# Order of the gated-linear-attention steps in a two-layer streaming encoder: decays, readings and gated product placed elsewhere

### What is the reference?

```python
# per layer: h = rmsnorm(x); q, k, v, r, fz, B, C, x_in, g_A, g_B = split(h @ W_in)
log_a = log_sigmoid(fz @ w_fg2 + b_fg) / 16          # decay of each key channel
# 4 heads of 128 key and 256 value channels; chunks of 64 frames
cum     = cumsum(log_a, within chunk)
kd      = k * exp(cum_end - cum)
gamma   = exp(cum_end)                               # whole-chunk decay
def step(state, (q_i, kd_i, v_i, g_i)):
    state = g_i * state + kd_i^T v_i                 # "key-value products"
    o_i   = q_i state                                # "readings": every frame reads its chunk's END state
    return state, o_i
o  = o * rsqrt(mean(o*o over 256) + 1e-6) * gla_norm_g
o  = o * silu(r)                                     # "gated product"
ya = o @ w_oa
yb = (B * conv3(C * x_in)) @ w_ob
x += (sigmoid(g_A) * ya + sigmoid(g_B) * yb) @ w_o
x += (silu(h2 @ W_gate) * (h2 @ W_up)) @ W_down      # h2 = rmsnorm(x), hidden width 2816
# after both layers: final rmsnorm
```

### What does the change do?

`g_C` is cut in two: the gated product becomes a function of its own, `g_N`. The tables of where the steps stand are written anew. `u_gam` moves from ahead of `rest` to behind its unit 0, directly ahead of the first `g_U`. The readings of slice ts-1 stand directly ahead of the first `g_U` of slice ts, its gated product one numbered unit later, and its `g_T` behind unit `ts * step + 5`. The second `g_U` of a slice stands three numbered units behind the first (two before, in all tiles but the first). The last slice has its readings behind unit `3 * step + 6`, its gated product one unit later and its `g_T` behind the last unit of `rest`.

```diff
--- before.py
+++ after.py
@@ -590,9 +590,14 @@
                 kk = act.do(A.activation(out=rs2[ri][:, :], in_=ss[ri][:, :], func=AF.Ln, scale=1.0 / 256, bias=epsb[:, 0:1]))
                 act.after(kk)
                 kk = act.do(A.activation(out=rs2[ri][:, :], in_=rs2[ri][:, :], func=AF.Exp, scale=-0.5))
+                loc["rs2"] = kk
+
+
+            def g_N(ts):
+                ri = ts % 2
                 for hh in range(4):
                     hp = hh // 2
-                    dve.after(kk, *loc["grs"][ts], st["ogtok_used"][ri])
+                    dve.after(loc["rs2"], *loc["grs"][ts], st["ogtok_used"][ri])
                     ko = dve.do(V.scalar_tensor_tensor(out=ogtok[ri][:, hh * 256:(hh + 1) * 256],
                                                        in0=pb[BO[hp]][:, (hh % 2) * 256:(hh % 2 + 1) * 256],
                                                        scalar=rs2[ri][:, hh:hh + 1], in1=grs_v[:, ts, hh * 256:(hh + 1) * 256],
@@ -748,7 +753,6 @@
                 if i == 0 and ts == 0:
                     add(0, None, lambda: split_gate_weights(1))
                     add(0, None, make_ident16)
-            add(2, None, u_gam)
             rest = [("r%d" % hf, lambda hf=hf, ts=ts: u_r(hf, ts)) for hf in range(2) for ts in range(NTS)]
             for cc in range(8):
                 n = "c%d" % cc
@@ -759,16 +763,22 @@
             for n in range(2 * ahead):
                 rest.insert(13 + 4 * n, ("m%d" % (n // 2), lambda n=n: u_gate(n // 2, n % 2)))
             gla = {}
-            for ts in range(NTS) if i == 0 else ():
-                gla[ts * 9] = [(2, lambda ts=ts: g_U(ts, 0))]
-                gla[ts * 9 + 3] = [(2, lambda ts=ts: g_U(ts, 1))]
-                gla[ts * 9 + 6] = [(4, lambda ts=ts: g_C(ts))]
-                gla[ts * 9 + 10] = [(3, lambda ts=ts: g_T(ts))]
-            for ts in range(NTS) if i > 0 else ():
-                gla[ts * 7] = [(2, lambda ts=ts: g_U(ts, 0))]
-                gla[ts * 7 + 2] = [(2, lambda ts=ts: g_U(ts, 1))]
-                gla[ts * 7 + 5] = [(4, lambda ts=ts: g_C(ts))]
-                gla[ts * 7 + 10] = [(3, lambda ts=ts: g_T(ts))]
+            at = lambda n, c, fn: gla.setdefault(n, []).append((c, fn))
+            step = 9 if i == 0 else 7
+            at(0, 2, u_gam)
+            for ts in range(NTS):
+                if ts > 0:
+                    at(ts * step, 4, lambda ts=ts: g_C(ts - 1))
+                at(ts * step, 2, lambda ts=ts: g_U(ts, 0))
+                if ts > 0:
+                    at(ts * step + 1, 0, lambda ts=ts: g_N(ts - 1))
+                at(ts * step + 3, 2, lambda ts=ts: g_U(ts, 1))
+                if ts > 0:
+                    at(ts * step + 5, 3, lambda ts=ts: g_T(ts - 1))
+            last_c = 3 * step + 6
+            at(last_c, 4, lambda: g_C(3))
+            at(last_c + 1, 0, lambda: g_N(3))
+            at(len(rest) - 1, 3, lambda: g_T(3))
             for n, (blk, fn) in enumerate(rest):
                 add(8, blk, fn)
                 if n == 8 and i + 1 < NL:
```

### What did one profiled run look like?

How to read it: one execution, slowest core, us unless ns; L and a number is a source line. 1 busy time by engine, 2 the same in 40 slices (tenths; PEclk the granted TensorE clock), 3 DMA queues, 4 the chain that set the end, 5 groups by cost and what they waited for, 6 DMA issues and landing times.

```text
span 4596.2 us, 65436 instructions; the slowest of 8 cores (4584.7 to 4596.2 us)
## 1 busy us (share of the span) xinstructions
PE 4505.3 (98%) x21437; PEld 2052.7 (45%) x21866; DVE 2436.7 (53%) x4442; ACT 2015.5 (44%) x3979; POOL 104.2 (2%) x198
## 2 busy tenths in 40 slices
PE   7899999999999999999999999999999999999999
PEld 3344444444444444444444444444444444444444
DVE  5554464635646355463553646546465564645644
ACT  4444443444434444344443445434454444544433
POOL 0000000000000000000000000000000000000000
PEclk9999999999999999999999999999999999999999
DMA  9988877565554444444788897776654444444443
GB/s 193 169 189 187 201 208 207 161 184 187 167 172 156 154 171 148 168 157 147 192 183 195 189 189 203 188 192 184 175 190 159 166 166 153 166 143 159 143 157 137
DMA packets 133226, 799.15 MB, mean 174 GB/s; under 512 B 13600, under 2 KB 16032, under 8 KB 68640
## 3 DMA queue, kind: packets, MB, share of 16 engines
q1 hardware_dynamic: 89872, 529.30, 33.1%
q0 software_dynamic: 27936, 181.81, 23.5%
q10 hardware_dynamic: 15088, 83.83, 4.5%
HBM read 862.12 MB, written 114.29 MB: 212 GB/s over the span
## 4 chain that ended last, share of the span: by engine, by line
PE 92%; ACT 2%; DVE 2%; issue 2%; DMA 1%; ACTq 0%; DVEq 0%; SPq 0%; POOLq 0%
PE pb L295 62%; PE pb L847 13%; PE pb L818 13%; PE pb L480 1%; PE pb L546 1%; ACT sb_sqj L586 1%; PE pb L453 1%; PE pb L576 1%; PE pb L608 1%; ACT sb_sg L364 1%; ACT sb_sg L362 1%; DVE sb_ogtok L596 0%; PE pb L498 0%; DMA sb_wsl<-w 0%; PE pb L467 0%
## 5 line engine op out<-in xcount | busy, mean ns | idle before, releaser
L295 PE MATMUL pb<-sb_h,sb_wsl 128*128 128x512 bf16 x8277 | 1908.2, 379 | 25.9 <-DVE sb_hid L369 7.7
L295 PEld LDWEIGHTS pb<-sb_h,sb_wsl 128*128 128x128 bf16 x8448 | 814.4, 98 | 1006.7 <-issue 58.0
L369 DVE TENSOR_TENSOR sb_sg<-pb,sb_sg 128x512 f32<-128x512 f32 x608 | 416.5, 690 | 953.0 <-ACT sb_sg L366 733.3
L362 ACT ACTIVATE sb_sg<-pb 128x512 f32<-128x512 f32 x736 | 434.7, 591 | 1103.5 <-PE pb L295 629.6
L818 PE MATMUL pb<-sb_h,sb_wsl 128*128 128x512 bf16 x2754 | 658.9, 379 | 5.3 <-issue 1.3
L847 PE MATMUL pb<-sb_hid,sb_wsl 128*128 128x512 bf16 (+1 forms) x2832 | 623.6, 372 | 3.8
L295 PE MATMUL pb<-sb_wsl,sb_h 128*128 128x512 bf16 x2498 | 593.6, 381 | 7.4 <-ACT sb_sg L366 2.0
L364 ACT ACTIVATE sb_sg<-sb_sg 128x512 f32<-128x512 f32 x736 | 463.5, 630 | 70.5 <-ACT sb_sg L362 3.8
L366 ACT ACTIVATE sb_sg<-sb_sg 128x512 f32<-128x512 f32 x736 | 463.4, 630 | 68.6 <-ACT sb_sg L364 1.5
L847 PEld LDWEIGHTS pb<-sb_hid,sb_wsl 128*128 128x128 bf16 x2904 | 284.2, 98 | 324.1
L818 PEld LDWEIGHTS pb<-sb_h,sb_wsl 128*128 128x128 bf16 x2816 | 270.4, 98 | 334.7 <-issue 20.3
(11 more groups left out here) (85 smaller groups left out, 2665.8 us busy)
## 6 DMA issues: line engine op xcount, KB each, us to landing
sb_wsl<-scr SPq DMA_DIRECT2D x310, 1024.0 KB, 5.4
sb_wsl<-w POOLq DMA_DIRECT2D x122, 1024.0 KB, 11.1
sb_wsl<-scr SPq DMA_DIRECT2D x98, 768.0 KB, 5.4
sb_wsl<-scr SPq DMA_DIRECT2D x86, 704.0 KB, 4.1
scr<-sb_wsl ACTq DMA_DIRECT2D x54, 1024.0 KB, 11.2
sb_wsl<-w POOLq DMA_DIRECT2D x42, 704.0 KB, 8.3
sb_wsl<-w POOLq DMA_DIRECT2D x30, 768.0 KB, 11.5
xs<-sb_xT SPq DMA_DIRECT2D x8, 2048.0 KB, 12.5
```

The costliest lines, as they stand in the source:

```text
L295: ins = P.matmul(out, a, b, start=(j == 0), stop=(j == n - 1))
L362: k = act.do(A.activation(out=buf[:], in_=pb[b][:, :], func=AF.Exp, scale=-1.0))
L369: return V.tensor_tensor(out=out, in0=a, in1=b, op=ALU.mult)
```

### How fast was the old version?

| | |
|---|---|
| times of the kernel before, two runs | 4593.57 and 4900.65 us (median 4747.11) |
| the profiled execution: its own time, its span | 4597.36 us, 4596.2 us |
| spans of the eight cores in it | 4584.7 to 4596.2 us |
| mean granted TensorE clock of each core | 0.998 to 0.999 |
| busy: PE, VectorE, ScalarE | 4505.3 us (98%), 2436.7 us (53%), 2015.5 us (44%) |
| chain that ended last | PE 92%, ACT 2%, DVE 2%, issue 2%, DMA 1% |

### What was predicted before the run?

The prediction took TensorE to bound the kernel wherever the change acts. From 4593.57 us it summed -6 (lead-ins), -3 (state-update wait) and +2 (bank wait), rounded to 4587 us, range 4566 to 4610 us.

### What happened to the run time?

The kernel needs nearly the same time, 0.23% less.

| | before | after |
|---|---|---|
| median of all runs | 4595.86 us (22 runs) | 4581.46 us (23 runs) |
| lowest run | 4592.70 us | 4578.34 us |
| ratio after to before | | 0.9977, 95% interval 0.9967 to 0.9988 |
| the profiled execution: own time, span | 4597.36 us, 4596.2 us | 4602.55 us, 4601.3 us |
| spans of the cores | 4584.7 to 4596.2 us | 4568.2 to 4601.3 us |

The kernel became faster by 0.23%, about 10.6 us. That is within the 2% of "same", but clear of the measurement's uncertainty. The 18 runs of after that the ratio rests on include three of about 4602 us, the profiled one among them, in which some cores had a granted clock of 0.991 or 0.992; the medians of the runs behind the ratio, 4594.4 and 4581.0 us, are 13.4 us apart.

What follows compares the result with a forecast made beforehand.

Steps and rivals of the forecast that it cites:

- No matmul is added or removed, so only the seams and the small waits can change: TensorE from 1000 to 4500 us: only seams between units and small waits, 7.7 us and 3.6 us, can change.
- Four lead-ins less per tile: TensorE, readings and turned decays directly ahead of key-value products: 64 lead-ins less in 16 tiles, about 6 us.
- The wait for the state update: TensorE, second key-value product of a slice a unit later: takes most of the 3.6 us wait, -3 in the sum.
- The third slice's transposes and the last readings: Last slice's readings follow the third slice's transposes by one unit only: 2 us of waiting for their bank allowed.
- The later gated product: VectorE loses up to 89.1 us of waiting for the root; TensorE gains at most part of 7.7 us.
- The way to the other side: VectorE's state updates and gated product hold four banks; TensorE loses 1.73 us per slice, 111 us: 4705 us; little weight.

### Why was the prediction right, and where it was mis-sized?

The prediction said 4587 us, 6.6 us less than before, with a range from 4566 to 4610 us; the median is 4581.46 us and the ratio 0.9977 (0.9967 to 0.9988), about 10.6 us less, or 13.4 us by the medians of the runs behind the ratio. Direction and class were right, but the size was short by two fifths to a half, and 0.96 of the chances lay on a class 2% wide to either side, which so small a change could hardly leave. The parts of the sum were off both ways: the lead-ins were put too high and the stalls too low.

The main cause of the gain is that TensorE, the bound engine, stalls less. The span of the core that is compared here fell from 4585.4 to 4571.0 us, 14.4 us. About 4 us of it are lead-ins, the 0.09 to 0.10 us that a block of small matmuls starts late behind a full group: 166 are left of 208. The other 10 us or so are stalls, and they left for a different reason in each half of the span:

- In the second half, because VectorE no longer stands idle at the gated product, waiting for ScalarE's root, and because the second key-value product has one unit more for the state update ahead of it. A tile of 284.40 us took 283.54 us with the later product alone, 283.85 us with the longer distance alone and 282.62 us with both. With the full change it took 283.32 us: the new places of the readings give part of this back.
- In the first half, most likely because the readings of the first slice no longer stand among the eight output-gate products, where ScalarE's sigmoids set a pace of 1.93 us a unit against TensorE's 1.73. A tile of 282.20 us took 282.43 us with the later product alone, 282.20 us with the longer distance alone and 282.42 us with both. Only with the new places as well did it take 281.46 us, and there it needs all three parts: with the product put back at the root it took 283.26 us, with the old distance 282.08 us. That ScalarE's pace is the reason fits the timelines; no run moved these readings alone.

Step by step:

- "No matmul is added or removed, so only the seams and the small waits can change": right. Both traces have the same matmuls at the same granted clock, 1.00 in the compared tiles.
- Four lead-ins less per tile, 64 in all, about 6 us: right in mechanism, too high in number. The trace has 42 fewer, 4.0 us. The list of a tile's units puts three readings directly ahead of key-value products; in the second half a woven feed-forward product parts two of them. The turned decays, the fourth, met the first key-value product directly in the tile looked at in the second half, not in that of the first, where a feed-forward unit was woven in too. With the readings moved a unit away from the key-value products, the lead-in stood in the timeline again (1.82 us for a group of 1.73), and the kernel took 0.9988 of before; that number also holds new waits for bank 6 and for an output-gate bank. The Trainium skill, TensorEngine Tiling (Array Packing), section Key Properties, says that changing the tiling mode drains TensorE. The trace agrees where a full group is followed by small tiles (about 0.1 us), but between readings (128x64 tiles) and key-value products (64x128) none shows: the readings' block takes 0.56 us whether a full group or those products follow.
- The wait for the state update, 3 us by a distance of three units: the wait fell from 3.6 us to nothing, as said, and the longer distance alone brought some 4 us. But the prediction took the distance for a small help. With the old distance in the changed kernel the wait was 7.3 us and the time 1.0010 of before: state update and gated product lie so close in VectorE's order now that the distance is needed to keep the gain at all.
- The third slice's transposes and the last readings, 2 us of waiting allowed: one wait of 2.1 to 2.6 us, once in the whole run (in the first tile), and small ones elsewhere. Right in size.
- The later gated product, nothing in the sum, "at most part of the 7.7 us": this is the term that was mis-sized most. TensorE's wait for the feed-forward product fell from 7.5 to 3.0 us with the full change and to nothing with the later product alone, and put alone into the kernel before, the later product gave 0.9988 of its time, half of the whole gain.
- Stalls that no wait row shows had no term at all: 0.44 us in one tile of the first half, in bits of 0.2 us under matmuls whose ends are modelled. I had read the list of waits as the whole of the stalls. The Trainium skill, Perfetto Trace Analysis, section Tensor Engine Instruction, says that the profiler estimates a matmul's end; the trace agrees, since PE counts as busy for 282.12 of 282.20 us in a tile that lost 0.44 us. The distance between starts is what tells.
- The way to the other side, a unit lost per slice or 4705 us, did not come about; but its mechanism, VectorE's backlog holding banks, is real. With the product at the root and the readings beside the products it cost 1.80 us in a tile of the first half and made the kernel slower than before (1.0019).

The parts don't add over the whole. The later product alone gave 0.9988; the longer distance alone some 4 us, though its ratio of 1.0006 (0.9980 to 1.0032) holds one long run; the two together in the old place 0.9980, not to be told from the 0.9977 of the full change. The new places help in the first half (281.46 us against 282.42 us a tile) and hurt in the second (283.32 against 282.62). Whether a placement with the first half's order of after and the second half's order of the other gains on both was not tried.

### What carries over to other kernels?

Where an engine runs in order, an instruction whose input is still being made holds up the ready work behind it, and that can reach the bound engine though the waiting engine is busy for only 53% of the time. But look at each stretch by itself: 1.7 us of product moved one unit later shortened a tile of the second half by 0.86 us and lengthened one of the first by 0.23 us. Where units of two lists are woven, count neighbours in the woven order and not in one list: 64 seams by the list were 42 in the trace. When several small steps of a chain are set beside each other to save seams, give the next user of their result more distance in the same edit, or the backlog takes back more than the seams gave. And where matmuls overlap, count stalls by the distance between the starts of equal groups, tile by tile, since neither busy time nor the list of waits holds them all.

### What did the runs show of the hardware?

- A block of small-tile matmuls behind a full 128x512 matmul starts 0.09 to 0.10 us late, and the first full one behind it pays no more; two small-tile blocks of different shapes in a row pay it once. Transposes (128x128) pay none: in the tile of before, eight of them started on the pace of the group ahead.
- A sigmoid in three steps on a 128x512 tile in float32 keeps ScalarE 1.93 us from one start to the next (0.60, 0.63 and 0.63 us and the gaps), 0.2 us more than TensorE takes for eight 128x512 matmuls (1.73 us). A row of such products runs at ScalarE's pace once the free banks are used up: in the tile shown, TensorE's groups then start 1.93 and 1.92 us apart.
- At a granted clock of 1.00 the time of one and the same tile of the first half repeats within 0.03 us from core to core (282.19 to 282.22 us before, 281.46 us after), so that differences of 0.1%, which need many runs by the whole time, are read from one trace.
